# A block-inversion mask moved from TensorE and VectorE to GpSimd in a gated delta-net scan

**Profiler page.** How to read it: one execution, slowest core, us unless ns; L and a number is a source line. 1 busy time by engine, 2 the same in 40 slices (tenths; PEclk the granted TensorE clock), 3 DMA queues, 4 the chain that set the end, 5 groups by cost and what they waited for, 6 DMA issues and landing times.

```text
span 3614.8 us, 58963 instructions
## 1 busy us (share of the span) xinstructions
PE 3491.2 (97%) x25316; PEld 2878.6 (80%) x25316; DVE 2070.9 (57%) x2865; ACT 863.0 (24%) x1644; POOL 353.9 (10%) x320
## 2 busy tenths in 40 slices
PE   8999999999999999999999999999999999999998
PEld 6777888877778887879897987788888686668886
DVE  3665777646657776655554555522245653864347
ACT  2243001222420013433343321100022103720021
POOL 0000000000100000034204420300000001502000
PEclk9999999999999999999999999999999999999999
DMA  4311544333034444100010031121112231022222
GB/s 169 111 36 54 200 186 163 135 111 99 13 115 186 186 151 156 47 26 3 31 48 15 3 135 59 59 70 59 60 69 70 95 122 47 1 76 99 94 95 92
DMA packets 51459, 320.56 MB, mean 89 GB/s; under 512 B 7132, under 2 KB 7644, under 8 KB 16648
## 3 DMA queue, kind: packets, MB, share of 16 engines
q1 hardware_dynamic: 30240, 220.21, 16.8%
q10 hardware_dynamic: 20968, 96.65, 7.5%
HBM read 299.94 MB, written 9.56 MB: 86 GB/s over the span
## 4 chain that ended last, share of the span: by engine, by line
PE 79%; DVE 7%; PEld 6%; DMA 3%; issue 2%; ACT 2%; PEldq 1%; POOL 0%; ACTq 0%; POOLq 0%; another core or an unknown queue 0%; DVEq 0%; SPq 0%
PE psum L553 20%; PE psum L554 19%; PE psum L555 19%; PE psum L2562 4%; PE psum L2569 4%; DMA pieces_in<-pieces 2%; PEld psum L553 2%; PEld psum L555 2%; PEld psum L554 2%; PE psum L1395 1%; PE psum L1379 1%; PE psum L1368 1%; PE psum L2699 1%; PE psum L749 1%; PE psum L3514 1%
## 5 line engine op out<-in xcount | busy, mean ns | idle before, releaser
L553 PE MATMUL psum<-xt_operands,pieces_hi 128*128 128x512 f32 (+1 forms) x2544 | 939.1, 369 | 18.9 <-DVE xt_operands L809 9.0
L554 PE MATMUL psum<-xt_operands,pieces_hi 128*128 128x512 f32 (+1 forms) x2544 | 927.4, 365 | 0.0
L555 PE MATMUL psum<-xt_operands,pieces_lo 128*128 128x512 f32 (+1 forms) x2544 | 927.0, 364 | 0.0
L553 PEld LDWEIGHTS psum<-xt_operands,pieces_hi 128*128 128x128 f32 x2544 | 480.8, 189 | 105.6 <-issue 15.3
L553 PE MATMUL psum<-pieces_hi,xt_operands 128*128 128x512 f32 x1338 | 530.4, 396 | 13.3 <-DVE pieces_lo L600 9.4
L555 PEld LDWEIGHTS psum<-xt_operands,pieces_lo 128*128 128x128 f32 x2544 | 480.4, 189 | 77.1
L554 PEld LDWEIGHTS psum<-xt_operands,pieces_hi 128*128 128x128 f32 x2544 | 481.1, 189 | 72.8
L554 PE MATMUL psum<-pieces_lo,xt_operands 128*128 128x512 f32 x1338 | 522.9, 391 | 0.0
L555 PE MATMUL psum<-pieces_hi,xt_operands 128*128 128x512 f32 x1338 | 522.8, 391 | 0.0
L610 DVE TENSOR_TENSOR pieces_lo<-pieces_in,pieces_hi 128x2048 fp32r<-128x2048 f32 x190 | 443.5, 2334 | 5.3
L567 DVE CAST pieces_hi<-pieces_in 128x2048 fp32r<-128x2048 f32 x190 | 237.7, 1251 | 301.6 <-PE psum L553 147.1
(11 more groups left out here) (376 smaller groups left out, 4145.2 us busy)
## 6 DMA issues: line engine op xcount, KB each, us to landing
pieces_in<-pieces SPq DMA_DIRECT2D x210, 1024.0 KB, 4.8
x_mem<-ada ACTq DMA_DIRECT2D x28, 1024.0 KB, 4.8
arena<-ada ACTq DMA_DIRECT2D x20, 1024.0 KB, 4.8
arena<-mods ACTq DMA_DIRECT2D x8, 512.0 KB, 15.0
arena<-arena ACTq DMA_DIRECT2D x32, 128.0 KB, 4.6
xt_values<-arena ACTq DMA_DIRECT2D x8, 384.0 KB, 9.0
x_park<-x_mem ACTq DMA_DIRECT2D x1, 3072.0 KB, 14.0
o_park<-arena ACTq DMA_DIRECT2D x2, 1536.0 KB, 5.1
```

What stands on the lines that cost most here:

```text
L553: signal_later(k, pe.matmul(out, sh, mh, start=start, stop=False))
L554: signal_later(k, pe.matmul(out, sh, ml, start=False, stop=False))
L555: return pe.matmul(out, sl, mh, start=False, stop=stop)
```

**Timings so far.**

- three runs: 3616.82, 3624.94, 3625.13 us (median 3624.94)
- profiled execution: 3616.55 us, span 3614.8 us
- TensorE busy: 3491.2 us, 97% of the span
- VectorE, ScalarE, GpSimd busy: 57%, 24%, 10%
- granted TensorE clock, mean: 0.991 of full
- the two scans: about 1569 to 1779 us and 1912 to 2121 us of the span

**Reference program.**

```python
def _chunked_gated_delta(q, k, v, g, beta, s0):     # called for both directions
    ...
    a_low = jnp.where(strict, jnp.einsum('bhnid,bhnjd->bhnij', kb, k) * gamma, 0.0)
    ...
    uw = lax.linalg.triangular_solve(eye + a_low, rhs, left_side=True, lower=True, unit_diagonal=True)
    ...
    def step(s, inp):
        v_new = u_n - w_n @ s                       # (einsums shortened)
        o_n = qd_n @ s + qk_n @ v_new
        s = s * jnp.exp(gl_n) + kd_n^T @ v_new
```

**Modification.** TensorE's `ul` only turns the diagonal blocks now, to one quarter bank; the two unturned copies go. A new GpSimd operation `lm` multiplies the whole `low` (128x512) with a 128x128 mask `diagonal16` where it lies in SBUF, into the tile `t`, which is free by then. `a1` takes its unturned operand from `t` rather than from `l1`, and so waits for `lm` too. `lm.0` stands in GpSimd's queue behind `dlow.1` and ahead of `x1.0`, `lm.1` behind `x1.0` and ahead of `kd.1`. VectorE's `ulm` reads 256 columns rather than 512. `lvm` reads `low` in SBUF, as two instructions of 64 partitions each, and no longer waits for `ul`'s bank. `diff` of the next step, which writes `t`, waits for `a1` of this one. The mask is built once for each scan by three VectorE instructions in the stage before.

```diff
+def diagonal_mask_dve(k, dve, e):
+    e.link(dve.memset(k.diagonal16, 0.0))
+    for r in (slice(0, 64), slice(64, P)):
+        dve.tensor_copy(k.diagonal16[r, r], cols(C2, k.c2, "b16")[r, :])
...
     split_dve(k, e, 1)
+    diagonal_mask_dve(k, dve, e)
...
-    "pool": order("x1.1' kd.0' s1.1' s1.0' dup.0 dlow.0 oa.0' dup.1 dlow.1 x1.0 kd.1 bv.1 bv.0 oa.1' "),
+    "pool": order("x1.1' kd.0' s1.1' s1.0' dup.0 dlow.0 oa.0' dup.1 dlow.1 lm.0 x1.0 lm.1 kd.1 bv.1 "
+      "bv.0 oa.1' "),
...
-TAKEN = dict(gb="diff", kk="low0", qk="qg", ul="lvm", ...
+TAKEN = dict(gb="diff", kk="low0", qk="qg", ul="ulm", ...
...
         ready(s, d, "ul", ("low",))
-        low, out = low_of(k, s, d), middle2(k, "ul", s, d)
-        for h in range(HALF):
-            for r in PAIRED:
-                pe.matmul(out[r, 0, h, :], low[r, h, r], eye[r, :], start=True, stop=True)
-        for r in PAIRED:
-            last = pe.matmul(out[r, 1, :, :], eye[r, :], low[r, :, r], start=True, stop=True)
-        st.done(last)
+        low = low_of(k, s, d)
+        st.done(blocks(middle(k, "ul", s, d), lambda h, r: low[r, h, r], lambda h, r: eye[r, :], PAIRED))
...
     def a1(s, d):
-        square(s, d, "a1", "l1", "ulm")
+        if not runs(s):
+            return
+        ready(s, d, "a1", ("ulm", "lm"))
+        out, lower, upper = middle2(k, "a1", s, d), lambda h, r: k.buf[d]["t"][r, h, r], of(d, "l1", 0)
+        blocks(out[:, 1, :, :], upper, lower, PAIRED)
+        st.done(blocks(out[:, 0, :, :], lower, upper, PAIRED))
...
-        tt(s, d, "diff", k.buf[d]["t"], ps("gb", s, d), col(PRE, s, d), ALU.subtract, "gb")
+        tt(s, d, "diff", k.buf[d]["t"], ps("gb", s, d), col(PRE, s, d), ALU.subtract, "gb", "-a1")
...
-            mask = cols(C2, k.c2, "b16").unsqueeze(1).broadcast_to([P, 2 * HALF, 64])
-            tt(s, d, "ulm", k.buf[d]["l1"].rearrange("p a h c -> p (a h) c"),
-               middle2(k, "ul", s, d).rearrange("p a h c -> p (a h) c"), mask, ALU.mult, "ul")
+            mask = cols(C2, k.c2, "b16").unsqueeze(1).broadcast_to([P, HALF, 64])
+            tt(s, d, "ulm", k.buf[d]["l1"][:, 0, :, :], middle(k, "ul", s, d), mask, ALU.mult, "ul")
...
-            tt(s, d, "lvm", k.buf[d]["lv"], middle2(k, "ul", s, d)[:, 1, :, :], mask, ALU.mult, "ulm")
+        st.begin("lvm", s, d, ("low",))
+        for r in PAIRED:
+            last = dve.tensor_tensor(k.buf[d]["lv"][r, :, :], low_of(k, s, d)[r, :, r],
+                                     cols(C2, k.c2, "corner16")[r, :].unsqueeze(1).broadcast_to([64, HALF, 64]), ALU.mult)
+        st.done(last)
...
+    def lm(s, d):
+        tt(s, d, "lm", k.buf[d]["t"], low_of(k, s, d), heads(k.diagonal16), ALU.mult, "low")
```

More of the change, by code:

```diff
@@ L1911, in place2 @@
     k.rt = lasting.take(2, 512)
+    k.diagonal16 = k.rt[:, 1, P:2 * P]
     k.c2 = lasting.take(N_C2)
@@ L2438 @@
 PE_AT = {n: key for key, (engine, n) in AT.items() if engine == "pe"}
-TAKEN = dict(gb="diff", kk="low0", qk="qg", ul="lvm", a1="l2c", x2="x2a", a2="l4c", x4="x4a", a3="l8c", x8="x8a", wy="wya", xx0="xf", z0="z0c", y1="y1c", xx1="v1c", w2="w2c", y2="y2c", xx2="v2a", ks="r1", vn="vnc", o1="t1", o2="t2", su="s2")
+TAKEN = dict(gb="diff", kk="low0", qk="qg", ul="ulm", a1="l2c", x2="x2a", a2="l4c", x4="x4a", a3="l8c", x8="x8a", wy="wya", xx0="xf", z0="z0c", y1="y1c", xx1="v1c", w2="w2c", y2="y2c", xx2="v2a", ks="r1", vn="vnc", o1="t1", o2="t2", su="s2")
 IN_BLOCKS = ("xx0",)
@@ L2869, in ulm @@
         if runs(s):
-            mask = cols(C2, k.c2, "b16").unsqueeze(1).broadcast_to([P, 2 * HALF, 64])
-            tt(s, d, "ulm", k.buf[d]["l1"].rearrange("p a h c -> p (a h) c"),
-               middle2(k, "ul", s, d).rearrange("p a h c -> p (a h) c"), mask, ALU.mult, "ul")
+            mask = cols(C2, k.c2, "b16").unsqueeze(1).broadcast_to([P, HALF, 64])
+            tt(s, d, "ulm", k.buf[d]["l1"][:, 0, :, :], middle(k, "ul", s, d), mask, ALU.mult, "ul")
     def lvm(s, d):
-        if runs(s):
-            mask = cols(C2, k.c2, "corner16").unsqueeze(1).broadcast_to([P, HALF, 64])
-            tt(s, d, "lvm", k.buf[d]["lv"], middle2(k, "ul", s, d)[:, 1, :, :], mask, ALU.mult, "ulm")
+        if not runs(s):
+            return
+        st.begin("lvm", s, d, ("low",))
[3 more added lines that the diff above has]
+        st.done(last)
     def grow(s, d, name, src, *needs):
@@ L2974, in scan_pool @@
         x1(t - 1, 1); kd(t - 1, 0); s1(t - 1, 1); s1(t - 1, 0); dup(t, 0); dlow(t, 0); oa(t - 1, 0); dup(t, 1)
-        dlow(t, 1); x1(t, 0); kd(t, 1); bv(t, 1); bv(t, 0); oa(t - 1, 1)
+        dlow(t, 1); lm(t, 0); x1(t, 0); lm(t, 1); kd(t, 1); bv(t, 1); bv(t, 0); oa(t - 1, 1)
 def head_norm_act(k, e, mix, nt, sq):
```

**Predicted.** TensorE, busy for 97% of the span, was taken to bound the kernel. -3.1 (turns 0) + 10 x 0.27 + 10 x 0.95 = +9.1 us, added to the mean 3620.9, gave 3630 us; range 3614 to 3641.

**Effect.** Change in run time: +0.19%.

| | before | after |
|---|---|---|
| median of 22 runs each | 3622.49 us | 3627.57 us (3623.55 to 3636.63) |
| ratio, 95% interval | 1 | 1.0019 [1.0012, 1.0025] |
| profiled execution | 3616.55 us, span 3614.8 | 3636.63 us, span 3634.7 |
| first scan | 212.93 us | 216.03 us |
| second scan | 211.99 us | 216.54 us |

A scan is measured from its first matmul to the first one of the next stage. One of the executions of before took 12,697 us, whose cause wasn't looked for; it doesn't move the median and is left out of the ratio. Turn 0 ends where GpSimd's first s1.1' begins, and a full turn is the distance from one s1.1' to the next.

The account below looks back on a forecast made before the run.

Parts of the forecast that it names:

- Rival A: Full turns: only a1.0 waits, rr.0 or x1.1' might just be in time; -0.4 us, 3620.5 us; chance 0.22.
- B: At a1.0: lm.0 is ready when TensorE comes, so the kernel is faster, -12.8 us, 3608 us; chance 0.08.
- C: lvm.1's halves wait at the port, x4.1' waits; another 1.0 us a turn, +19 us, 3640 us; chance 0.20.
- The two matmuls, -0.97 a turn: TensorE's ul.0 and ul.1: dropping the matmuls saves 0.53 and 0.44 us, if nothing else were late.
- First wait: a1.0 waits 1.24 us for lm.0 and is 0.71 us later; less ul.1's 0.44, net +0.27 us per full turn.
- Second wait: GpSimd's tail: late bv.0 and oa.1' hold up rr.0 and x8a.0, making wy.0' 0.91 us late; taken as 0.95 per full turn.
- the prediction's other order: If rr.0 goes ahead of oa.1', oa.1' and x1.1' are pushed and x2.1' waits some 0.6 us.
- The port: A GpSimd operation and a VectorE one with two SBUF inputs don't run together; dup.1 takes 1.80 rather than 1.26 us.
- lvm's halves: VectorE's lvm.0 halves end at about 1650.98 and 1651.42, and low.1 at 1652.13, where it ended at 1651.44.
- the prediction's estimate: By the quadrant rule lvm's second half and low.1 lose some 0.08 us overlap each; bv.0 0.16 us later, sum +1.6 us more.
- Turn 0, -1.56 each: First turn of each scan: a1.0 starts 1.12 us earlier, and with ul.1's 0.44 that saves 1.56 us, 3.1 in all.
- The mask's setup: Three mask instructions, below a microsecond together, cost nothing where VectorE idles 7.13 us; uncovered, under 2 us.

Follow-up runs that it names:

- e5: Changed kernel without lm (a1's unturned operand zeroed) and with lvm read from PSUM as one instruction, computation incomplete: 3612.54 us, ratio 0.9970.
- e10: Changed kernel with lm kept but lvm read from PSUM as one instruction, computation incomplete: 3620.89 us, ratio 1.0004.
- e2: Changed kernel with bv.0 moved ahead of lm.1 in GpSimd's order: 3621.92 us, ratio 1.0004.
- e6: Changed kernel with rr.0 and rr.1 moved behind qg.1 in VectorE's order: 3621.38 us, ratio 1.0007.
- e1: Changed kernel without lm (a1's unturned operand zeroed), lvm still from SBUF, computation incomplete: 3628.58 us, ratio 1.0014.
- e7: Changed kernel with three orders changed: lm.0 ahead of dlow.1, x1.1 in its own turn behind kd.1, rr late: 3619.64 us, ratio 0.9994.
- e4: The change made in direction 1 alone, direction 0 as in the kernel before: 3622.89 us, ratio 1.0006.
- e8: The change in direction 1 alone, with bv.0 ahead of lm.1: 3616.03 us, ratio 0.9992.
- e3: Changed kernel with lm.0 moved ahead of dlow.1 in GpSimd's order: 3635.00 us, ratio 1.0045.
- e9: e7 with VectorE's x2a.0 also moved ahead of s2.1' and r1.0: 3614.60 us, ratio 0.9991.
- e11: e8 with the change in direction 0 too, but only in turn 0 of each scan: 3611.89 us, ratio 0.9976.
- e12: e7 with lvm read from the one PSUM block, computation incomplete: 3615.44 us, ratio 0.9982.

**Why the prediction was right.**

It said 3630 us, slower by some 9; it is 3627.57, slower by 6.9 by the ratio. Rival A (only a1.0 waits) is excluded by the wait in front of wy.0', B by the wait in front of a1.0, C by the absence of one in front of x4.1'. Step by step:

- **The two matmuls, -0.97 a turn.** e5 leaves them out with nothing in their place: -0.94.
- **First wait.** a1.0 was to start 1.24 us later than TensorE could, and 1.35 us after dlow.1's end. It starts 1.20 us later (2.29 us behind su.1' in the timeline above, 1.09 in the earlier trace rows; the 1.13 of the view is counted from the end of su.1's records) and 1.40 us after dlow.1. Two operations took 2.50 us together, so lm is 1.25, where 1.27 was taken. e10 shows the net price with lvm kept in PSUM: +0.23 a turn against before (predicted +0.27).
- **Second wait.** From a1.0 to wy.0' it was to be 8.6 us, and is 8.49. bv.0 was to end 7.7 us after dlow.1: dlow.1 ends near 1625.20, bv.0 at 1632.93. wy.0' was to be 0.91 us late, and is 0.89: it starts 1.98 us behind the products in front of it (1633.11), which took 1.09 in before; the view's wait is 0.82. e2 and e6, which take rr.0 out of the way, remove it and so show the chain; the prediction's other order (x2.1' waits 0.6) is what remains of it there, at 0.4 and 0.2. Together the two steps were to make a turn longer by 1.22 us; it is 1.09. The whole scans were to be longer by 9.1, and are by 7.65.
- **The port.** The prediction used the exclusion of GpSimd and two-input VectorE work for rr.0, rightly (1.74 us). One reading was loose: dup.1 is longer by 0.54 us, and not by the whole 0.69 of low.0. The Trainium skill's GPSIMD Engine Reference, section Key points, says that GpSimd contends with VectorE instructions that have two SBUF inputs; this row and e1's agree.
- **lvm's halves.** low.1 was to end 2.13 us after lm.0, and ends 2.12 after. The Trainium skill's page VectorE: DVE Perf Modes, section Two Vector instructions with no wait between them, says that an instruction whose input starts in another quadrant of partitions is held until those before it have finished. The rows agree with this rule, and the 0.16 us that the prediction's estimate put on top for it had been counted already. A VectorE instruction of these rows starts about 0.08 us before the record in front of it ends (below, 1682.69 against 1682.09 + 0.69). The two halves of e7, 0.41 to 0.42 us each, take 0.85 together, and low.1 starts 0.03 us after they end (1682.06). There is no overlap behind either, and the prediction's sum, with 0.44 for a half and 0.71 for low.1, had none from the start.

```profile
1681.21 0.85 DVE L2888 TENSOR_TENSOR pieces_hi_values<-x_mem,arena 64x256 f32<-64x256 f32 x2
1682.09 0.69 DVE L2856 TENSOR_TENSOR arena<-x_mem,arena 128x512 f32<-128x512 f32 x1
1682.69 0.68 DVE L2856 TENSOR_TENSOR arena<-psum,arena 128x512 f32<-128x512 f32 x1
```

The halves of lvm.0 in e7 by their line, duration in ns as minimum, median and maximum:

```profile
L2888 DVE TENSOR_TENSOR pieces_hi_values<-x_mem,arena x24: 406/416/424, 1580.6 to 2088.1; 64x256 f32<-64x256 f32 x24
```

- **Turn 0, -1.56 each.** -2.46 and -1.12. The chain itself is as said, ul.0 to a1.0 shorter by 1.13 (predicted 1.12). The rest is the clock, which the prediction left out. In both kernels it falls to 1.2 GHz in turn 0 while TensorE waits for low.0 (4.9 us). In the second scan the level comes back to 2.4 GHz at the same distance from the turn's start, but the work is further on: a2.0, at 2.4 GHz in before (0.98 us from its start to x2.0's), falls in part into the slow stretch in after (1.47 us), which takes ul.1's 0.44 away again. In the first scan the slow stretch was shorter in after (6.8 us, from 1588.5) than in before (10.2 us, from 1575.7), so its mean over the turn is 0.87 where before has 0.82, the row below. It was the long one in the three kernels with the old direction 0 (before, e4, e8), and the short one in the seven with the new that zero no tile (after, e2, e3, e6, e7, e9, e11); of the four that zero one, e1 and e10 had the long, e5 and e12 the short. So the short stretch seems to come with the shorter chain, by one execution of each kernel; what sets it isn't shown. The prediction had no term for either effect of the clock, and that they nearly cancel in the sum (-3.58 for -3.1) is luck.

```profile
1568.89:1597.88 28.99, 23.30 (x492) 20.98 (x494) 15.62 (x25) 6.96 (x14) 14.03 (x12) 0.82 0.02 4
```

- **The mask's setup** is hidden, as said.

What was missing is a term, not a step, and it doesn't show in this kernel. The prediction charged lvm's move to SBUF only as a delay of low.1 within the second wait, and beside lm this is right: after against e10 it costs 0.86 us a turn, which is that wait. Without lm, e1 against e5, it costs 1.59, more than lm's +1.17, in other waits. The prediction came out near since lm's wait covers these; read term by term, it would have told someone to take away lm, and e1 shows that this doesn't help. I had drawn that conclusion in e1's expectation myself, and it fell.

**Where the rest lies.** In e1 the recorded waits of TensorE are 1.17 us a turn, the turn is longer by 1.59; in e7 0.4 of 0.95, in e12 0.15 of 0.44. Distances of starts find the difference. From a1.0's start to x4.0's it is 4.55 us in e5 (the rows below), 6.10 in e1 (from 1624.65), 5.47 in e7 (1645.85 to 1651.32) and 4.92 in e12 (1654.21 to 1659.13). So 1.55, 0.92 and 0.37 us of the losses have arisen when x4.0' starts. The view's waits are smaller for two reasons: each is counted from the end of records that last 0.63 us or more where the next start could be 0.47 behind, and a short one isn't printed (ul.1 of e7 starts 0.3 us late without a wait in its row).

```profile
1678.21 1.15 PE L2579 MATMUL psum<-x_mem 64*64 64x64 f32 x32
...
1682.76 0.63 PE L2579 MATMUL psum<-pieces_hi_values,x_mem 64*64 64x64 f32 x16
```

This also tells why lm costs 0.44 us a turn in e12. There lm.0 stands ahead of dlow.1, so low.1 starts 2.57 us after a1.0 (1689.36 against 1686.79), where it is 1.45 in e5 (1679.66 against 1678.21). From low.1 on VectorE works without a gap through s2.1' and r1.0 to x2a.0, and x4.0' needs x2a.0. A few hundredths of a microsecond a turn stay open.

**What to carry to other kernels.**

A kernel whose other engines seem half idle can still have a queue that is full at the place that matters: add up the queue from the operation that TensorE needs, not the busy share of a turn. Where an edit moves several things, price each by leaving it out (a square of four kernels) before repairing an order: the wait that shows may be hiding a dearer one. And look at the first and last turn apart from the full ones, since a change may win there and lose in between; keeping direction 0's part for turn 0 alone gave the fastest complete version, though its lead on e8 isn't clear of the noise. Count a wait by the distance of starts, since a view can show less than was lost. And an edit has no fixed price: lvm's move cost 0.51, 0.86 or 1.59 us a turn, by what stood beside it.

**What the runs showed of the hardware.**

- A VectorE tensor_tensor with two SBUF inputs and a GpSimd one exclude each other for a whole instruction, and when both have work queued they alternate: in e1, halves of 1.85 us for two (0.84 undisturbed in the same turn, at 1633.55), low.1 1.42 rather than 0.69, oa.1' 1.71 rather than 1.26. VectorE's reads of PSUM in the same stretches keep their 0.41 to 0.42 us (128x256) and 0.68 us (128x512).
- So taking lvm's input from SBUF in two halves rather than from PSUM in one, on the same engine and for the same product, cost 1.59 us a turn where lm was absent, 16 us in all: e1's 1.0014 against e5's 0.9970. By the estimate above, the port is the larger part of it, the split the smaller.
- Behind a change of the starting partition (0 to 64 and back) a VectorE tensor_tensor didn't start before the one in front had ended: 0.01 to 0.03 us after its end, where others of the same rows start 0.08 us before.
- TensorE's granted clock was at 1.2 GHz for a stretch of the turns 0, during or just behind an idle time of 3.9 to 5.7 us, and in three turns of e3 just behind one of 1.7 us.
